# Second layer: half of a modulation group moves from attention to between the router's steps

## The chip, the cores and the metric

The kernel runs on one NeuronCore of a Trainium2 chip. The metric is the device time of one launch in microseconds (us). Engines are named as in the profile: PE (TensorE matmul), PEld (TensorE weight load), DVE (VectorE), ACT (ScalarE), POOL (GpSimd), SP (the queue that issues the weight loads).

## The reference, cut to what matters

Two decoder layers run over 288 tokens (256 of a prompt, 32 of eight sample sequences), width 1024, all in f32. Each layer turns a condition vector into six modulation vectors; the last two, `sc2` and `gt2`, are the group that the change splits. `sc2` is needed ahead of the router, `gt2` only after the experts.

```python
mod = jax.nn.silu(c) @ w_ada_l + b_ada_l                      # (1024) @ (1024 x 6144)
sh1, sc1, gt1, sh2, sc2, gt2 = split(mod, 6)
h = rms_norm(x, g_mix_l) * (1.0 + sc1) + sh1
mix, new_rows = mixer_block(h, ...)                           # two attentions, gates, projections, w_out
x = x + gt1 * mix
h = rms_norm(x, g_ffn_l) * (1.0 + sc2) + sh2
x = x + gt2 * hier_moe(h, ...)                                # router, then 32 experts, two per token
```

## The kernel before

All weights come from HBM as slabs of 1 MB (128 partitions x 2048 f32), in the order that `stream` lists, into a ring of 12 slots. SP walks that list and issues a slab when `w_free` says that the slot's last user is done; PE raises `w_free`. Eight further slabs of late experts go to spare memory (`extra`, L472), issued by SP at fixed places of the same list: five of them when the projections' slots are reused, one with the first out slot, the last two at the first expert's slots. The pages of the sample sequences' cache are issued by SP as well (L468).

A modulation group is one product of 9 conditions (padded to 32 rows) with a 1024 x 2048 matrix: eight slabs, one for each 128 rows k, and for each k four multiplies of 512 columns, each into its own strip of 32 partitions of one PSUM bank (`modulation`, L700). ACT copies the bank to `mraw` (`copy_out`, L1368), PE turns it by four transposes (`turn_modulation`, L744), and DVE adds the bias into `mod` (`add_bias`, L1602). In layer 1 the group 1 is done ahead of time and group 2 (`mod2`, its transposes `mt2`) stands in `BETWEEN`, at the last but one of the attention's steps: PE does the scores of unit 9, then mod2, then the transposes of unit 8's probabilities. ACT walks the same list, so its copy of mod2 stands ahead of its copies of unit 8's transposes and of unit 9's exponentials (L1467).

After attention come the projections and the output product (L662), then the router: DVE picks groups and experts step by step (L1817 to L1844), PE transposes the tokens (L1097, "hs" L1104 and L1107), counts the experts' tokens (L1118 to L1124, "rank") and gathers the tokens by one-hot products (L1149, L1154) that ACT drains (L1525). Between these steps layer 0 multiplies a group of the next layer (`next_modulation`, L712; ACT's copy at L1511; the transposes "next_t" between "rows", L1167, and the second half of the gather). Layer 1 has nothing to put there and issues two pairs of dummy multiplies (`keep_warm(2)`, L671). The PSUM banks of such jobs are given out in turn, four banks in the order of `plan`, so a job waits until the job four places ahead is drained.

Then each expert is three slabs: two for gate and up (L1180 for the first, L1237), one for down (L1225), with the transposes (L1246) and the combination (L1212, L1215) between. An expert's slots are freed when its products are done, and the first expert frees two (L1275).

Of the kernel before, what the change touches and what calls it, by code (L numbers as in the profile page):

```python
# [8 lines left out]
ALU = mybir.AluOpType  # L9
# [89 lines left out]
def plan(l):  # L99
# [20 lines left out]
    jobs += [f"h{n}" for n in range(4)] + ["hs", "rank"]  # L120
    jobs += [f"x{k}.0" for k in range(FAR, KD)] + ["rows"]
    if l + 1 < DEPTH:
        jobs += ["next_t"]
    jobs += [f"x{k}.1" for k in range(FAR, KD)]
# [17 lines left out]
def stream(l):  # L142
    dense = [(l, pair) for pair in range(P_QI, P_EXP)]
    if l:
        ahead = [(l, P_MOD1 + k) for k in range(KD)]
        dense = ahead[:EARLY] + dense[:1] + ahead[EARLY:] + [entry for entry in dense[1:] if entry not in ahead]
    if l + 1 < DEPTH:
        dense += [(l + 1, P_MOD0 + k) for k in range(KD)]
    return dense + [(l, P_EXP + j) for j in range(3 * N_EXP) if j not in APART]
# [85 lines left out]
def decoder_trunk(nc, wstream, small, consts, pages, page_table, x_in, c_in, gfin,  # L235
                  y_out, ka_out, kb_out, ki_out, vp_out, vs_out):
    with ExitStack() as ctx:
# [83 lines left out]
        drow = [hflat[:, (6 + i) * T:(7 + i) * T] for i in range(2)] + [pads[:, i * T:(i + 1) * T] for i in range(2)]  # L321
        rows4 = [sm[0:4, l, S_WR:S_WR + T] for l in range(DEPTH)]
        rows_dram = nc.dram_tensor("rows_of_tokens", [DEPTH, 4, T], F32, kind="Internal").ap()
        hit = [hflat[:, i * T:(i + 1) * T] for i in range(2)]
# [61 lines left out]
        counted = Signal(sem("counted"), 1)  # L386
        next_done = Signal(sem("next_done"), (1, 0))
        next_kept = Signal(sem("next_kept"), (1, 0))
        normed = Signal(sem("normed"), (KD // 2, KD))
# [68 lines left out]
        def _(sp):  # L458
# [33 lines left out]
            for i, (l, pair) in enumerate(STREAM):  # L492
# [26 lines left out]
                if i >= RING:  # L519
                    sp.wait_ge(w_free, i - RING + 1)  # L520
                sp.dma_start(ring[:, i % RING, :], wstream[l * PAIRS + pair]).then_inc(w_in[i % RING], 16)

# [98 lines left out]
        def _(pe):  # L621
# [23 lines left out]
            for l in range(DEPTH):  # L645
# [48 lines left out]
                def modulation(r, of, name):  # L694

                    ps = job(name)
                    for k in range(KD):
                        w = weights((P_MOD0, P_MOD1, P_MOD2)[r] + k, of)
                        for c in range(4):
                            last = mm(ps[32 * c:32 * c + 32, :], sc[:, k, :], w[:, c * 512:(c + 1) * 512],  # L700
                                      start=(k == 0), stop=(k == KD - 1), skip_group_check=True)
                        if k < KD - 1:
                            last.then_inc(w_free, 1)
                    filled(last, name)
                    free_after(name)

                def next_modulation(part):
# [27 lines left out]
                def turn_modulation(raw, name):  # L735
# [5 lines left out]
                    else:  # L741
                        banks.wait_drained(pe, l, raw)
                    for j in range(4):
                        last = nc.tensor.transpose(ps[:, j * 128:(j + 1) * 128], mraw[:, j * 128:(j + 1) * 128], ident)  # L744
                    filled(last, name)
# [364 lines left out]
                if l + 1 < DEPTH:  # L1110
                    next_modulation(range(NEXT_EARLY))

                else:
                    keep_warm(2)

# [13 lines left out]
                else:  # L1129
                    keep_warm(2)  # L1130

# [3 lines left out]
                def gather(hf, k0):  # L1135
# [3 lines left out]
                    for c in range(4):  # L1139
                        if k0 == 0 and hf:  # L1140
                            far_kept.wait(pe, l, c + 1)
                        if k0 == 0 and hf == 0 and c == FAR - 1 and l + 1 < DEPTH:
                            next_kept.wait(pe, l)
# [24 lines left out]
                filled(last, "rows")  # L1168
                if l + 1 < DEPTH:
                    turn_modulation("next", "next_t")  # L1170
                gather(1, 0)
# [181 lines left out]
        def _(a):  # L1353
# [11 lines left out]
            for l in range(DEPTH):  # L1365
# [8 lines left out]
                def between(names):  # L1374
                    for name in names:
# [3 lines left out]
                        elif name[:3] == "mod":  # L1379
                            copy_out(name, mraw[:, :], banks.ap(l, name))  # L1380

# [125 lines left out]
                route.wait(a, l, R_GAP)  # L1507
                rexp.up(act(dest[:, 6, :], dest[:, 5, :], ACT.Exp))
                if l + 1 < DEPTH:
                    next_done.wait(a, l)  # L1510
                    next_kept.up(act(mraw[:, :], pzs[:, :], ACT.Copy))  # L1511
                rexp.wait(a, l)
                act(stat[:, 0, 0:1], stat[:, 0, 0:1], ACT.Silu).then_inc(silu_set, 1)
# [52 lines left out]
        def _(d):  # L1566
# [14 lines left out]
            for l in range(DEPTH):  # L1581
# [16 lines left out]
                def add_bias(r, of, name):  # L1598
# [5 lines left out]
                        banks.ap(l, name).rearrange("p (j c n) -> p c j n", j=4, c=4)[:, :, :, 0:NCOND],  # L1604
                        bc(sm[:, of, S_BA + r * 16:S_BA + (r + 1) * 16].rearrange("p (c j) -> p c j", c=4).unsqueeze(3), shape),
                        ALU.add), l, name)
                    banks.wait_drained(d, l, name)
# [123 lines left out]
                for u, (br, tb, pair) in enumerate(UNITS):  # L1731
# [27 lines left out]
                    for j in range(n):  # L1759
                        soft.up(V.tensor_scalar(s[:, j, :], s[:, j, :], stat[:, 3, j:j + 1], None, ALU.mult))  # L1760
                add_bias(2, l, "mt2")
                gain(1, l, S_GF, SC2)
# [144 lines left out]
                if l + 1 < DEPTH:  # L1907
                    add_bias(0, l + 1, "next_t")
                    gain(0, l + 1, S_GM, SC1)

                d.wait_ge(rows_spread, (l + 1) * (16 * 2))
# [191 lines left out]
```

## Time and profile before

| | us |
|---|---|
| median of 3 runs | 1030.97 (1030.39 to 1032.67) |
| the profiled execution | 1030.78 |
| its span | 1029.0 |
| PE busy | 936.7 (91%) |
| DVE busy | 380.1 (37%) |
| ACT busy | 293.8 (29%) |
| DMA | 320.04 MB, mean 311 GB/s |

The span is cut into 40 slices of 25.7 us on the page; layer 1's attention, projections and router are slices 24 to 32 and its experts the slices behind. PE is busy in the records nearly all the time, which says little: the chain of waits and the timeline of a stretch tell whether another engine waits for it there.

### The profile page before, as it was taken

What the parts mean: (1) busy time and instruction counts of PE and PEld (TensorE: products, weight loads), DVE (VectorE), ACT (ScalarE), POOL (GpSimd) and SP (SyncE); (2) the same over time, 40 slices, a digit from 0 to 9 for tenths busy, and PEclk for the clock granted to TensorE, in tenths of its full rate; (3) what the DMA queues carried; (4) which work ended last, traced back from release to release, by engine and by line L of the source; (5) the groups of instructions that cost most, each with busy time, mean ns of one, the idle gap of its engine ahead of it and who ended that gap; (6) DMA issues with size and microseconds to landing.
All of it is one profiled execution on the core that took longest, in us unless ns stands there. A gap on an engine that the chain in (4) does not pass through costs nothing.

```text
span 1029.0 us, 22410 instructions
## 1 busy us (share of the span) xinstructions
PE 936.7 (91%) x7790; PEld 590.8 (57%) x7791; DVE 380.1 (37%) x1086; ACT 293.8 (29%) x685; POOL 71.8 (7%) x146
## 2 busy tenths in 40 slices
PE   5899999899989997878999999999999999788896
PEld 3677777377854443434456777766786454343443
DVE  3138632223361332323342484242327133222334
ACT  2245656410132110111144356561014211110112
POOL 1012000000100000000002110000010000000000
PEclk9999999999999999999999999999999999999999
DMA  9988233999397999999998942269732599999991
GB/s 345 375 295 355 90 121 98 388 421 418 116 377 264 421 422 421 420 402 418 422 420 288 422 164 85 90 236 420 300 124 82 212 420 422 422 421 411 414 422 72
DMA packets 71694, 320.04 MB, mean 311 GB/s; under 512 B 6298, under 2 KB 32354, under 8 KB 35650
## 3 DMA queue, kind: packets, MB, share of 16 engines
q1 hardware_dynamic: 68800, 314.86, 76.9%
q10 hardware_dynamic: 2690, 3.70, 1.1%
q8 instruction: 56, 0.92, 0.4%
q0 software_dynamic: 128, 0.40, 0.1%
q14 instruction: 20, 0.16, 0.0%
HBM read 316.42 MB, written 2.52 MB: 310 GB/s over the span
## 4 chain that ended last, share of the span: by engine, by line
PE 70%; DMA 12%; ACT 6%; DVE 5%; issue 4%; SPq 2%; POOLq 0%; POOL 0%; ACTq 0%; DVEq 0%; PEldq 0%
PE ps L662 22%; DMA ring<-wstream 12%; PE ps L1237 9%; PE ps L810 6%; PE ps L1212 5%; PE ps L1246 5%; PE ps L1225 5%; PE ps L1149 3%; PE ps L1215 3%; SPq L481 2%; PE ps L875 1%; ACT work L1467 1%; PE ps L700 1%; DVE work L1683 1%; DVE top L1682 1%
## 5 line engine op out<-in xcount | busy, mean ns | idle before, releaser
L1237 PE MATMUL ps<-ring,h 128*32 128x512 f32 x896 | 114.8, 621 | 21.9 <-DMA ring<-wstream 14.6
L662 PE MATMUL ps<-h,ring 128*128 128x288 f32 x512 | 131.0, 409 | 1.0 <-ACT work L1378 1.0
L662 PE MATMUL ps<-work,ring 128*128 128x288 f32 x512 | 128.2, 409 | 0.0
L662 PEld LDWEIGHTS ps<-h,ring 128*128 128x128 f32 x512 | 94.9, 190 | 28.7 <-issue 4.0
L662 PEld LDWEIGHTS ps<-work,ring 128*128 128x128 f32 x512 | 96.0, 190 | 25.4
L1539 ACT ACTIVATE mraw<-ps 128x512 f32<-128x512 f32 x64 | 38.2, 597 | 240.8 <-PE ps L1237 240.3
L1921 DVE SCALAR_TENSOR_TENSOR h<-pads,rms,h 128x288 f32<-128x288 f32 x128 | 60.7, 516 | 93.1 <-issue 93.1
L1246 PEld LDWEIGHTS ps<-fold,mraw 128*128 128x128 f32 x512 | 61.9, 191 | 53.6 <-ACT mraw L1539 46.3
L1246 PE MATMUL ps<-fold,mraw 128*128 128x32 f32 x512 | 68.8, 278 | 23.3 <-PE ps L1225 19.1
L1929 DVE COPY yb<-ps 128x256 f32<-128x256 f32 x64 | 27.2, 425 | 167.4 <-PE ps L1225 167.4
L810 PE MATMUL ps<-h,ring 128*128 128x288 f32 x352 | 87.8, 408 | 0.3 <-ACT work L1407 0.3
L1212 PE MATMUL ps<-h,yb 32*128 32x256 f32 x1024 | 76.1, 400 | 3.9 <-issue 2.8
L810 PEld LDWEIGHTS ps<-h,ring 128*128 128x128 f32 x352 | 66.1, 190 | 21.6 <-issue 2.9
L1237 PEld LDWEIGHTS ps<-ring,h 128*32 128x32 f32 x896 | 22.9, 111 | 83.9 <-issue 56.4
L1225 PE MATMUL ps<-ring,cnt 128*32 128x256 f32 x960 | 63.3, 381 | 0.0
L1225 PEld LDWEIGHTS ps<-ring,cnt 128*32 128x32 f32 x960 | 31.0, 110 | 49.7 <-issue 39.2
L611 POOL COPY h<-work 128x256 f32 x64 | 26.1, 407 | 435.1 <-PE ps L1237 356.3
L1212 PEld LDWEIGHTS ps<-h,yb 32*128 32x128 f32 x1024 | 47.4, 184 | 10.4 <-issue 4.4
L1541 ACT ACTIVATE cnt<-ps 128x64 f32<-128x64 f32 x64 | 14.3, 224 | 110.6 <-PE ps L1246 110.6
L1927 DVE TENSOR_TENSOR h<-h 128x288 f32<-128x288 f32 x64 | 29.4, 459 | 38.9 <-PE ps L1215 38.6
L1215 PE MATMUL ps<-yb,h 32*32 32x256 f32 x512 | 41.2, 387 | 2.2 <-issue 2.2
L1495 ACT ACTIVATE work<-x 128x288 f32<-128x288 f32 x16 | 7.1, 444 | 123.9 <-DVE x L1792 123.9
(262 smaller groups left out, 1021.8 us busy)
## 6 DMA issues: line engine op xcount, KB each, us to landing
ring<-wstream SPq DMA_DIRECT2D x264, 1024.0 KB, 14.2
work<-wstream SPq DMA_DIRECT2D x16, 1024.0 KB, 14.7
work<-wstream SPq DMA_DIRECT2D x16, 512.0 KB, 11.6
work<-pages SPq DMA_DIRECT2D x32, 192.0 KB, 3.3
work<-pages SPq DMA_DIRECT2D x32, 128.0 KB, 2.2
x<-x_in SPq DMA_DIRECT2D x1, 1152.0 KB, 5.3
out_y<-h ACTq DMA_DIRECT2D x4, 288.0 KB, 2.1
cs<-consts SPq DMA_DIRECT2D x1, 834.0 KB, 10.0
```

Of the source, the lines that this page charges most:

```text
L662: last = mm(out, w[:, (k0 + k) * stride:(k0 + k) * stride + 128], rhs(k), start=(k == 0), stop=(k == n - 1))
L810: last = mm(ps[:, 0:T], w[:, t * 1024 + k * 128:t * 1024 + (k + 1) * 128], h[:, k, :], start=(k == 0), stop=(k == KD - 1))
L1149: mm(outs[c][:, 0:T], hrow[:, tb, (k0 + c) * 128:(k0 + c + 1) * 128], sel[:, tb, part], start=(tb == 0), stop=False, skip_group_check=True)
L1212: mm(zbanks[c][:, i * NP:(i + 1) * NP], yb[32 * c:32 * c + 32, i * 128:(i + 1) * 128], comb[32 * c:32 * c + 32, 0:NP], start=False, stop=l ...
L1215: last = mm(pzs[32 * c:32 * c + 32, 0:256], comb[32 * c:32 * c + 32, NP:T], yb[32 * c:32 * c + 32, :], start=False, stop=last_one, skip_gr ...
L1225: last = mm(py[32 * c:32 * c + 32, 0:256], hdn[:, f, :], w[:, f * D + c * 256:f * D + (c + 1) * 256], start=(f == 0), stop=(f == 1), skip_ ...
L1237: last = mm(pgu[32 * c:32 * c + 32, :], xs[:, k, :], w[:, c * 512:(c + 1) * 512], start=(k < 4), stop=(k >= 4), skip_group_check=True)
L1246: last = mm(pgut[:, i * BLK:(i + 1) * BLK], gu[:, i * 128:(i + 1) * 128], fold[:, :], start=True, stop=True)
L1539: act(gu, pgu[:, :], ACT.Copy).then_inc(gu_kept, 1)
L1921: V.scalar_tensor_tensor(hit[i], drow[2 + i], slot[:, bass.ds(at, 1)], drow[i], ALU.is_equal, ALU.mult).then_inc(hits, 1)
L1927: V.tensor_tensor(comb, hit[0], hit[1], ALU.add).then_inc(comb_ready, 1)
L1929: V.tensor_copy(yb[:, :], py[:, 0:256]).then_inc(y_kept, 1)
```

## The change

In layer 1 the eight slabs of group 2 are loaded as half slabs: a ring slot holds the `sc2` half of two k, or the `gt2` half of two k. Only the four slots of the `sc2` half stay where they were in the stream; the four of the `gt2` half come behind the output product's slabs, ahead of the experts. mod2 in attention multiplies 256 columns for each k and strip instead of 512 and turns two blocks instead of four. The `gt2` half is multiplied into the bank `pzs` in place of the two `keep_warm(2)`, four k at each place; ACT copies it (to a part of layer 0's router weights, no longer needed), PE turns it by two transposes (`late_t`) and DVE adds the bias. Layer 0 is unchanged.

```diff
 def plan(l):
-    jobs += [f"x{k}.0" for k in range(FAR, KD)] + ["rows"]
-    if l + 1 < DEPTH:
-        jobs += ["next_t"]
+    jobs += [f"x{k}.0" for k in range(FAR, KD)] + ["rows", "next_t" if l + 1 < DEPTH else "late_t"]
     jobs += [f"x{k}.1" for k in range(FAR, KD)]
 def stream(l):
-    dense = [(l, pair) for pair in range(P_QI, P_EXP)]
+    dense = [(l, pair) for pair in range(P_QI, P_EXP) if l + 1 < DEPTH or not P_MOD2 + KD // 2 <= pair < P_MOD2 + KD]
...
-    if l + 1 < DEPTH:
-        dense += [(l + 1, P_MOD0 + k) for k in range(KD)]
+    dense += [(l + 1, P_MOD0 + k) for k in range(KD)] if l + 1 < DEPTH else [(l, P_MOD2 + KD // 2 + i) for i in range(KD // 2)]
...
+        late_raw = sm[:, 0, 0:256]
...
-                sp.dma_start(ring[:, i % RING, :], wstream[l * PAIRS + pair]).then_inc(w_in[i % RING], 16)
+                if l == DEPTH - 1 and P_MOD2 <= pair < P_MOD2 + KD:
+                    half, two = divmod(pair - P_MOD2, KD // 2)
+                    first = l * PAIRS + P_MOD2 + 2 * two
+                    sp.dma_start(ring[:, i % RING, :].rearrange("p (k c) -> p k c", k=2),
+                                 wstream[first:first + 2, :, half * D:(half + 1) * D].rearrange("k p c -> p k c")).then_inc(w_in[i % RING], 16)
+                else:
+                    sp.dma_start(ring[:, i % RING, :], wstream[l * PAIRS + pair]).then_inc(w_in[i % RING], 16)
...
                 def modulation(r, of, name):
                     ps = job(name)
+                    if r == 2 and of == DEPTH - 1:
+                        half_modulation(ps, 0, range(KD), lambda last: filled(last, name))
+                        free_after(name)
+                        return
...
+                def half_modulation(ps, half, part, used):
+                    for k in part:
+                        w = weights(P_MOD2 + half * KD // 2 + k // 2)[:, (k % 2) * D:(k % 2 + 1) * D]
+                        for c in range(4):
+                            last = mm(ps[32 * c:32 * c + 32, 0:256], sc[:, k, :], w[:, c * 256:(c + 1) * 256],
+                                      start=(k == 0), stop=(k == KD - 1), skip_group_check=True)
+                        if k % 2 and k < KD - 1:
+                            last.then_inc(w_free, 1)
+                        elif k == KD - 1:
+                            used(last)
+
+                def late_modulation(part):
+                    def used(last):
+                        next_done.up(last)
+                        next_done.wait(pe, l)
+                        pe.sem_inc(w_free, 1)
+                    half_modulation(pzs, 1, part, used)
...
-                    for j in range(4):
-                        last = nc.tensor.transpose(ps[:, j * 128:(j + 1) * 128], mraw[:, j * 128:(j + 1) * 128], ident)
+                    halved = l == DEPTH - 1 and name in ("mt2", "late_t")
+                    src = late_raw if name == "late_t" else mraw
+                    for j in range(2 if halved else 4):
+                        last = nc.tensor.transpose(ps[:, j * 128:(j + 1) * 128], src[:, j * 128:(j + 1) * 128], ident)
...
                 else:
-                    keep_warm(2)
+                    late_modulation(range(KD // 2))
                 ps = job("rank")
...
                 else:
-                    keep_warm(2)
+                    late_modulation(range(KD // 2, KD))
...
-                        if k0 == 0 and hf == 0 and c == FAR - 1 and l + 1 < DEPTH:
+                        if k0 == 0 and hf == 0 and c == FAR - 1:
                             next_kept.wait(pe, l)
...
-                if l + 1 < DEPTH:
-                    turn_modulation("next", "next_t")
+                turn_modulation("next", "next_t" if l + 1 < DEPTH else "late_t")
...
-                            copy_out(name, mraw[:, :], banks.ap(l, name))
+                            n = 256 if l == DEPTH - 1 and name == "mod2" else 512
+                            copy_out(name, mraw[:, 0:n], banks.ap(l, name)[:, 0:n])
...
+                next_done.wait(a, l)
                 if l + 1 < DEPTH:
-                    next_done.wait(a, l)
                     next_kept.up(act(mraw[:, :], pzs[:, :], ACT.Copy))
+                else:
+                    next_kept.up(act(late_raw, pzs[:, 0:256], ACT.Copy))
                 rexp.wait(a, l)
                 act(stat[:, 0, 0:1], stat[:, 0, 0:1], ACT.Silu).then_inc(silu_set, 1)
...
-                add_bias(2, l, "mt2")
+                if l + 1 < DEPTH:
+                    add_bias(2, l, "mt2")
+                else:
+                    add_half_bias(0, "mt2")
...
                 if l + 1 < DEPTH:
                     add_bias(0, l + 1, "next_t")
                     gain(0, l + 1, S_GM, SC1)
+                else:
+                    add_half_bias(1, "late_t")
```

`add_half_bias` is `add_bias` over half the columns. The signals `next_done` and `next_kept` now count one in both layers.

## Rows read from the trace of the kernel before

**Rows 1.** The page, its first line

```profile
span 1029.0 us, 22410 instructions
```

**Rows 2.** Chain of waits, layer 1: start us, length us, engine, line, records

```profile
690.80 7.05 PE ps L700 x64
...
698.47 1.04 ACT work L1368 x2
...
708.34 37.06 PE ps L662 x152
```

**Rows 3.** Timeline there: start us, us, engine, line, [idle before <-releaser]

```profile
694.60 0.17 DVE L1750 TENSOR_SCALAR stat<-stat 128x2 f32<-128x2 f32 x1
...
697.87 0.60 ACT L1368 ACTIVATE mraw<-ps 128x512 f32<-128x512 f32 x1 [6.00 <-PE ps L700]
...
700.78 0.38 ACT L1368 ACTIVATE work<-ps 128x256 f32<-128x256 f32 x1 [0.24 <-PE ps L987]
```

**Rows 4.** Chain of waits through layer 1's router

```profile
779.96 1.91 PE ps L671 x4
...
783.07 0.58 PE ps L1124 x4
...
786.47 4.12 PE ps L1149 x16
...
796.63 0.50 PE ps L1167 x3
797.13 4.08 PE ps L1149 x16
```

**Rows 5.** Chain of waits in layer 1's experts, one expert's gate/up and down

```profile
820.19 1.85 PE ps L1237 x16
822.04 0.91 PE ps L1225 x16
```

**Rows 6.** Timeline of layer 1's router

```profile
781.18 0.26 DVE L1844 TENSOR_TENSOR work<-work 128x96 f32<-128x96 f32 x1
...
781.56 0.34 PEld L1118 LDWEIGHTS ps<-work,cs 128*128 128x128 f32 x2 [0.52 <-issue]
...
791.37 1.68 ACT L1525 ACTIVATE work<-ps,mod 128x288 f32<-128x288 f32 x4 [7.82 <-PE ps L1154]
...
796.08 1.68 ACT L1525 ACTIVATE work<-ps,mod 128x288 f32<-128x288 f32 x4 [3.04 <-PE ps L1154]
```

**Rows 7.** Chain of waits, layer 0's router, where next_modulation and next_t stand

```profile
289.04 5.33 PE ps L712 x48
294.39 0.61 ACT mraw L1511
295.00 0.24 issue
...
305.40 0.50 PE ps L1167 x3
...
306.49 3.88 PE ps L1149 x16
```

**Rows 8.** Windows: engines' busy us, last PEclk, DMA share, GB/s

```profile
607.00:690.00 83.00, 81.25 (x540) 59.89 (x548) 35.69 (x97) 51.47 (x115) 1.67 (x8) 1.00 0.34 118
...
776.00:778.00 2.00, 2.00 (x11) 2.00 (x10) 1.71 (x11) 1.29 (x2) 0.00 (x0) 0.50 0.89 377
...
784.00:806.00 22.00, 20.39 (x99) 13.38 (x97) 10.65 (x37) 5.03 (x12) 0.00 (x0) 1.00 0.09 30
...
814.00:816.00 2.00, 2.00 (x14) 0.48 (x9) 0.00 (x0) 0.00 (x0) 0.00 (x0) 0.50 1.02 385
```

**Rows 9.** Timeline, start of layer 1's experts: SP's issues, PE's first products, its waits

```profile
810.77 181.56 SPq L521 DMA_DIRECT2D ring<-wstream  x76
...
812.68 3.56 PE L1237 MATMUL ps<-ring,h 128*32 128x512 f32 x16 [1.70 <-POOL h L611]
...
911.05 1.06 PE L1237 MATMUL ps<-ring,h 128*32 128x512 f32 x8 [1.32 <-DMA ring<-wstream]
```

More of the change, by code:

```diff
@@ L386, in decoder_trunk @@
         counted = Signal(sem("counted"), 1)
-        next_done = Signal(sem("next_done"), (1, 0))
-        next_kept = Signal(sem("next_kept"), (1, 0))
+        next_done = Signal(sem("next_done"), 1)
+        next_kept = Signal(sem("next_kept"), 1)
         normed = Signal(sem("normed"), (KD // 2, KD))
@@ L1605, in add_bias, with add_half_bias @@
                         bc(sm[:, of, S_BA + r * 16:S_BA + (r + 1) * 16].rearrange("p (c j) -> p c j", c=4).unsqueeze(3), shape),
+                        ALU.add), l, name)
+                    banks.wait_drained(d, l, name)
+                def add_half_bias(half, name):
+                    first = (SC2, GT2)[half]
+                    banks.wait_full(d, l, name)
+                    banks.done(V.tensor_tensor(
+                        mod[:, first:first + KD, :].rearrange("p (c j) n -> p c j n", c=4),
+                        banks.ap(l, name)[:, 0:256].rearrange("p (j c n) -> p c j n", j=2, c=4)[:, :, :, 0:NCOND],
+                        bc(sm[:, l, S_BA + first:S_BA + first + KD].rearrange("p (c j) -> p c j", c=4).unsqueeze(3), [128, 4, 2, NCOND]),
                         ALU.add), l, name)
```

## The prediction

> **What bounds the kernel now.** I read the page first, for the span [rows 1], and then windows by stage: the weight stream moves 118 GB/s under attention and hardly anything under the gathers [rows 8], but paces the experts (below). So the bound differs by stage, and shares of the whole span say nothing about this change. Next I read the chain of waits from the second layer's last attention units on. There the reader is to see the modulation multiply itself on the chain, 7.05 us, and behind it on ScalarE its own copy-out and only then the two copies that stand ahead of the softmax's exponentials [rows 2, 3]. From 705 to 773 us the chain is TensorE's dense products almost without a break: rows 2 show one piece of 37.06 us, and the output product follows in the same way. Whatever arrives earlier at 705 us therefore arrives earlier at 773 us.
>
> The timeline says what else could hold that place. VectorE had the maxima of the last unit at 694.60 + 0.17 = 694.77 us; ScalarE then sat 6.00 us and was released by the modulation multiply, not by VectorE [rows 3]. So PE is what ends last here. In the router VectorE's one-hot and slot steps lead; PE fills the gaps with dummy multiplies (`keep_warm`, L671) [rows 4, 6]. In the expert stage SP issues 76 slabs from 810.77 us on, and PE waits for a slab once an expert from 873.79 us on, 1.3 us or less each time; the last of six such rows stands [rows 9]. That stage is paced by DMA, but DMA restarts only when the first expert frees slots, so it moves with the router's end.
>
> **The change part by part.** Each multiply in the code is two records. Before, mod2 of layer 1 is 64 records of 512 columns, in sixteen groups of four (one for each 32-column strip): 7.05 / 16 = 0.441 us a group [rows 2]. The experts' down product has the same shape with 256 columns: 16 records, four groups, take 0.91 us, so 0.228 us a group; the 512-column product beside it takes 1.85 / 4 = 0.463 [rows 5].
>
> 1. *Attention, half the columns.* 16 x 0.228 = 3.64 us instead of 7.05: **3.41 us off the chain**. Next late is VectorE's 694.77 us. The new multiply ends at 690.80 + 3.64 = 694.44 and the two copies take 1.04 us [rows 2], so even without the transposes between them the exponentials start no earlier than 695.5: VectorE has 0.7 us of cover or more and the whole saving passes. The copy-out falls from 0.60 to about 0.38 us (a 128x256 copy, [rows 3]), but the next copy needs those transposes, so I count 0, at most 0.1. Two transposes fewer (mt2) and a smaller bias add count 0: their result is wanted only after the projections have begun.
>
> 2. *Router, first half (four k).* It takes 8 x 0.228 = 1.82 us where the two dummies took 1.91 [rows 4]. The cover is VectorE: its one-hot ends at 781.18 + 0.26 = 781.44 and PE resumed at 781.56 [rows 6]. Cost 0; a gain is limited to the same 0.1 us.
>
> 3. *Router, second half.* From 783.07 + 0.58 = 783.65 on, 1.82 us, so to 785.47. New behind it are TensorE's wait for its own last product and ScalarE's copy of `pzs`, which gather's fourth bank needs before any gather product starts. In layer 0 that same chain shows 0.06 us from product to copy and 0.24 us from copy to gather [rows 7]: 785.47 + 0.06 + 0.38 + 0.24 = 786.15 us, and VectorE's selection lets gather start at 786.47 [rows 4]. Cost 0 with 0.3 us of cover; without it, every 0.1 us counts in full. On ScalarE the Silu table load queues behind the copy, and gather's first drain, its next user, is 5 us later, at 791.37 [rows 6].
>
> 4. *late_t.* Two transposes between "rows" and the second gather, on the chain. Layer 0 has four there: from the rows transposes to the end of the next 16 gather products it takes 306.49 + 3.88 - 305.40 = 4.97 us [rows 7], layer 1 takes 797.13 + 4.08 - 796.63 = 4.58 [rows 4]. Four cost 0.39, two **0.20 us**; the ends are 0.1 and 0.59 (306.49 - 305.90, all four on layer 0's chain). Its bank is that of x5.0, which ScalarE drains second of four copies (1.68 us from 796.08, so 796.9 [rows 4, 6]), before the rows transposes end at 797.13. The last gather banks now wait for VectorE's rows copy and the half bias (some 798 us), needed at 801.9.
>
> 5. *The stream.* Bytes and issues stay the same. Four half-slab loads become due later, projections and out earlier; DMA runs at 118 GB/s in 607 to 690 us [rows 8], so 4 KB pieces cost nothing there. SP passes three things in a new order: the five spare slabs now come before expert slab 0 rather than slab 4, the value pages before the second out slab, and the last four ring slabs wait for the late half's slots (about 781 to 786 us) with the sixth spare slab behind them. That is five slabs, 12 us at the pace of the experts (181.56 / 76 = 2.4 us a slab, [rows 9]), into a stretch where DMA is at 0.09 of its time for 22 us [rows 8]. Nobody waits for them before 810.77. Cost 0; a slab left over at the restart would cost those 2.4 us.
>
> Sum: -3.41 + 0.20 = -3.2 us. The profiled execution took 1030.78 us (span 1029.0 and 1.78 around it), 0.19 below the median of the three, so the forecast is 1030.78 - 3.2 = **1027.6 us**.
>
> What the groups show is that halving the columns halves the time (0.463 to 0.228 us). The Trainium skill, TensorE: Matmul & The Clock Gate, section Back-to-back issue gap, speaks against that: it states a sustained spacing of 81 ns a multiply for 128 columns and 131 ns for 512. Between them lies an estimate of 98 ns for 256, 0.39 us a group, by which the time would be some 1032.4 us. The rows of the same shape disagree, so its rule is kept as the third rival only.
>
> **The rivals.**
> - *The clock.* The granted clock is 1.2 GHz in 776 to 778 us, after TensorE had done small products (route logits and square sums), and again in 814 to 816, after idle time in front of the second expert [rows 8, 9], 2.4 elsewhere in the windows shown. The first is hidden behind VectorE's steps. The second stretches 16 products to 3.56 us where others take 1.85 [rows 5, 9], and the slots that feed DMA come late by that much. Shifted work can lose it or find another where PE leads: 1.7 us either way, 1025.9 or 1029.3. Taking the dummies out should not matter: layer 0 has the same kind of product there (L712), and its 48 keep 0.444 us a group [rows 7]. Chances 0.08 and 0.16.
> - *Something else takes the place of mod2,* or the second half lies on the path instead of in the dummies' place: 3.64 + 0.20 - 3.41 = +0.4 us, so 1031.2; partly so, between. For it speaks that PE does work in 20.39 of 22 us there [rows 8]; against it, that the dummies stand on the chain already [rows 4]. Chance 0.07.
> - *Slower: a floor per multiply.* If 256 columns cost as much as 512, attention saves nothing, the first half adds 3.53 - 1.91 = 1.6, the second ends 1.4 us behind the selection, and late_t adds 0.2: 1034.0. With g us a group, 7.05 - 16g is saved against (8g - 1.91) + (8g - 2.14) + 0.20 added, so it is slower from g = 0.34 on. The bounds are 0.228 (L1225) and 0.441 (mod2 itself); I take the former, the same shape, same strips, same ring. Chance 0.05.
> - *Slower: the refill.* If the late half's slots came free later than 810.77 - 12, so after about 798 us, slabs would be missing when the experts restart DMA, 2.4 us each: the second one makes it slower, 1027.6 + 4.8 = 1032.4. Against it stand the 12 us between that point and the 786 us above. Chance 0.04.
>
> **How the numbers follow.** The forecast has the remaining 0.60, as 1026.6 to 1028.6. A measurement of this kernel can tell some 0.2%, 2.06 us, from no change, so faster means below 1028.9. Faster: forecast and clock lost, 0.68, and a little of the clock found, 0.70. Slower: the last two and a little, 0.10. Within: 0.20. The range takes in the forecast and both clock cases, 0.84: 1025.7 to 1029.7.
>
> **What would show it.** Right: mod2 in layer 1 near 3.6 us; the exponentials behind it start 3.4 us earlier; the projections still one piece of 37 us; two late pieces of 1.8 us and PE resuming within 0.1 us of the one-hot; gather released by VectorE, not by the copy of `pzs`; 0.2 us between rows and gather; 76 slabs from the restart, which lies 3.2 us earlier. Wrong: groups near 0.4 us, gather released by ScalarE, PE waiting for a ring slab before 860 us, or a fall of the clock inside 690 to 806 us.

## The result, and the profile after

| | before | changed |
|---|---|---|
| median of 20 runs each (us) | 1034.57 (1030.32 to 1038.06) | 1030.53 (1024.68 to 1035.29) |
| ratio, 95% interval | | 0.9954 (0.9939 to 0.9968) |
| the profiled execution, its span | 1030.78, 1029.0 | 1031.89, 1030.1 |
| PE instructions of the matmul kind | 7790 | 7846 |

By the ratio the change takes 4.7 us off (3.3 to 6.3); the two medians lie 4.0 apart. The forecast was 1027.6 us, range to 1029.7: the time lies 0.8 us above the range, the gain by the ratio 1.5 us above the forecast gain. Both misses have to be explained, and they have different causes.

Chain of waits of the changed kernel through layer 1's attention, router and first experts (start us, length us, engine, line, records); L721 is now mod2, L667 the dense products, L1156 the end of "rank", L1181 the gather, L1199 "rows", L776 the transposes `late_t`, L1268 an expert's gate/up:

```profile
696.67 3.59 PE ps L721 x64
700.26 0.60 PE ps L994 x4
700.88 1.09 ACT work L1399 x2
701.97 1.04 ACT work L1499 x4
...
710.79 37.06 PE ps L667 x152
...
785.41 0.58 PE ps L1156 x4
...
788.81 4.12 PE ps L1181 x16
...
798.97 0.50 PE ps L1199 x3
799.47 0.37 PE ps L776 x2
799.84 3.88 PE ps L1181 x16
...
815.22 3.46 PE ps L1268 x16
...
829.30 1.18 issue
...
836.25 1.27 issue
```

Beside [rows 2, 4]: mod2 takes 3.59 us instead of 7.05; from its start to that of the projections it is 14.12 us instead of 17.54 (-3.42); the projections are one piece of 37.06 as before; from "rows" to the end of the next 16 gather products it is 803.72 - 798.97 = 4.75 us instead of 4.58. The two lines "issue" at the bottom had no counterpart at that place before; they matter below.

Timeline of the same kernel's router, beside [rows 4, 6]:

```profile
780.56 1.91 PE L721 MATMUL ps<-ring,sc 128*32 128x256 f32 x32
...
783.57 0.26 DVE L1892 TENSOR_TENSOR work<-work 128x96 f32<-128x96 f32 x1
783.94 0.30 PEld L1150 LDWEIGHTS ps<-work,cs 128*128 128x128 f32 x2 [1.95 <-issue]
...
785.90 1.93 PE L721 MATMUL ps<-ring,sc 128*32 128x256 f32 x32
...
787.90 0.39 ACT L1545 ACTIVATE sm<-ps 128x256 f32<-128x256 f32 x1 [3.64 <-PE ps L721]
...
788.81 4.12 PE L1181 MATMUL ps<-h,work 128*128 128x288 f32 x16 [0.97 <-DVE h L1922]
...
813.14 174.78 SPq L526 DMA_DIRECT2D ring<-wstream  x76
```

The late halves take 1.91 and 1.93 us, where the dummies took 1.91; PE resumes 0.11 us behind the one-hot (0.12 before); the gather is released by VectorE's selection, and ScalarE's copy had ended at 788.29, so the cover is 788.81 - 788.29 - 0.24 = 0.28 us. The last line is the surprise: SP issues its 76 slabs in 174.78 us, where it took 181.56 [rows 9].

To see where the time lies I cut each profile at two products of layer 1: the first of mod2, and the first of the first expert. "Stretch" is the time between them, "stage" that from the second to the end of the span. Each kernel has three profiles (the changed one's in the runs `after`, `again`, `after_c`, the other's in `before`, `before_again`, `before_c`):

| us | up to mod2 | stretch | stage | span |
|---|---|---|---|---|
| before | 690.73, 694.34, 692.23 | 115.88, 116.18, 115.75 | 222.39, 222.98, 224.52 | 1029.0, 1033.5, 1032.5 |
| changed | 696.60, 695.94, 692.03 | 112.53, 112.81, 112.54 | 220.97, 220.45, 220.53 | 1030.1, 1029.2, 1025.1 |
| difference of the means | +2.4 | -3.31 | -2.65 | -3.5 |

The stretch gains what was forecast. The stage, of which I said that it "moves with the router's end", gets 2.65 us shorter. The first column has none of the moved multiplies in it and varies by some 4 us between executions of one kernel: profiles alone can't give the difference of the times.

### The profile page after: what moved, and what is told of

It is laid out like the page before. It is cut to its first block, busy times and chain, and to the rows that moved or that the text cites. A ratio compares the mean times of both kernels' runs of the same rounds, so it can differ in the third digit from the quotient of the medians.

```text
span 1030.1 us, 22527 instructions
## 1 busy us (share of the span) xinstructions
PE 943.8 (92%) x7846; PEld 594.8 (58%) x7847; DVE 379.8 (37%) x1087; ACT 293.8 (29%) x686; POOL 72.0 (7%) x146
## 4 chain that ended last, share of the span: by engine, by line
PE 72%; DMA 12%; ACT 6%; DVE 5%; issue 3%; SPq 1%; POOLq 0%; POOL 0%; ACTq 0%; DVEq 0%; PEldq 0%
PE ps L667 22%; DMA ring<-wstream 11%; PE ps L1268 10%; PE ps L842 6%; PE ps L1243 5%; PE ps L1277 5%; PE ps L1256 5%; PE ps L1181 3%; PE ps L1246 3%; PE ps L816 2%; PE ps L907 1%; ACT work L1499 1%; DMA work<-wstream 1%; DVE work L1728 1%; DVE top L1727 1%
## 5 line engine op out<-in xcount | busy, mean ns | idle before, releaser
L1268 PE MATMUL ps<-ring,h 128*32 128x512 f32 x896 | 118.7, 637 | 19.5 <-DMA ring<-wstream 12.6
L667 PE MATMUL ps<-h,ring 128*128 128x288 f32 x512 | 131.0, 409 | 1.0 <-ACT work L1409 1.0
L667 PE MATMUL ps<-work,ring 128*128 128x288 f32 x512 | 128.2, 409 | 0.0
L667 PEld LDWEIGHTS ps<-h,ring 128*128 128x128 f32 x512 | 94.9, 190 | 28.7 <-issue 4.0
L667 PEld LDWEIGHTS ps<-work,ring 128*128 128x128 f32 x512 | 96.0, 190 | 25.4
L1268 PEld LDWEIGHTS ps<-ring,h 128*32 128x32 f32 x896 | 23.4, 113 | 84.4 <-issue 60.0
L1256 PE MATMUL ps<-ring,cnt 128*32 128x256 f32 x960 | 65.5, 388 | 0.0
```

The lines of the kernel that those rows point to most:

```text
L667: last = mm(out, w[:, (k0 + k) * stride:(k0 + k) * stride + 128], rhs(k), start=(k == 0), stop=(k == n - 1))
L1256: last = mm(py[32 * c:32 * c + 32, 0:256], hdn[:, f, :], w[:, f * D + c * 256:f * D + (c + 1) * 256], start=(f == 0), stop=(f == 1), skip_ ...
L1268: last = mm(pgu[32 * c:32 * c + 32, :], xs[:, k, :], w[:, c * 512:(c + 1) * 512], start=(k < 4), stop=(k >= 4), skip_group_check=True)
```

## The experiments

**Is the gain attention's half?** The changed kernel again, and the kernel before with mod2 of 256 columns alone (layer 1's second half of `gt2` is left out):

```diff
-                            last = mm(ps[32 * c:32 * c + 32, :], sc[:, k, :], w[:, c * 512:(c + 1) * 512],
+                            last = mm(ps[32 * c:32 * c + 32, 0:n], sc[:, k, :], w[:, c * n:(c + 1) * n],
```

> The changed kernel as it is, for the profile of another execution and as the yardstick of this call. Theory A (half the columns): the stretch from the start of layer 1's mod2 multiply to the first expert product is 112.5 us (112.53 in the first profile, 115.88 before), the rest of the gain measured over 20 runs (4.7 us in all) is the draw of the clock, so the time lies 3.2 us below before, ratio about 0.997. Theory B (the dummies): some 1.5 us more than that come from the dummy multiplies taken out. Theory C (the restart): some 1.4 us more come from the experts' stage, so from the first expert product to the end this execution again takes about 221 us where before took 222.3.

> The kernel before with one part of the change alone: mod2 of layer 1 multiplies, copies, turns and adds 256 columns instead of 512, from whole slabs as before; the dummies and the stream stay. The other half (gt2 of layer 1) is left out of the computation. Theory A: mod2 takes 3.6 us, the stretch from mod2's start to the first expert product 112.4 us (115.88 - 3.41 or 3.5), the time is that of the changed kernel less 0.2 us. Theories B and C: the stretch is the same but the time is some 1.5 us above that of the changed kernel.

Again 0.9952 (0.9934 to 0.997); attention's half alone 0.9964 (0.9943 to 0.9986), stretch 112.76 us, stage 220.44. So the stretch's 3.3 us are attention's. Its stalls (below) stood where the kernel before has them; its stage was short all the same. In that profile the clock did not fall behind the first expert (first down product 7.8 us behind the first expert product, 9.4 before), which is the likely reason; no run shows it alone.

**Do the dummies matter?** The kernel before without them, and the changed kernel with both pairs kept:

```diff
-                else:
-                    keep_warm(2)
```

> The kernel before without the two pairs of dummy multiplies in layer 1's router, nothing in their place. Theory A: VectorE leads there, so the stretch from mod2's start to the first expert product stays within 0.2 us of 115.88 and the time is that of before. Theory B: the time falls by some 1.5 us. A third possibility, that the dummies hold the clock up: the granted clock falls to 1.2 GHz in the gathers and the stretch grows by 1 to 3 us.

> The changed kernel with the two pairs of dummies kept as well, each ahead of its part of the late half (the second pair into another bank). Theory A: the places were filled by the dummies and hold no more than one of the two. The first pair pushes the rank products 0.5 us behind VectorE's one-hot (1.9 us where the clock falls on the transposes before), the second pushes the copy of the late half to about 2.1 us behind VectorE's selection; the stretch is 114.5 to 115.5 us, and gather is released by ScalarE. If the places had room for both, the stretch stays at 112.5 us.

Without dummies: 1.0019 (1.0004 to 1.0034), stretch 119.13 us. Windows of that kernel, then of the kernel before (`before_c`; busy us of each engine, last three columns granted clock, DMA share, GB/s):

```profile
784.00:788.00 4.00, 1.16 (x5) 1.06 (x5) 2.90 (x10) 0.00 (x0) 0.00 (x0) 0.50 0.00 0
788.00:792.00 4.00, 4.00 (x10) 2.77 (x10) 3.78 (x11) 0.00 (x0) 0.00 (x0) 0.54 0.00 0
```

```profile
784.00:788.00 4.00, 2.96 (x12) 1.61 (x12) 3.07 (x12) 0.80 (x2) 0.00 (x0) 1.00 0.00 0
788.00:792.00 4.00, 4.00 (x20) 2.88 (x20) 3.81 (x10) 0.00 (x0) 0.00 (x0) 1.00 0.02 4
```

With little to do ahead of the gather PE has 1.2 GHz in it, and the first 16 gather products take 6.16 us instead of 4.12. So the dummies help to hold the clock, and the late half does the same work in their place. They don't hold it always: in `before_again` it was 0.50 in 788 to 790 us, on the second pair itself, which took 3.32 us (the stretch was 116.18 us).

With both kept the ratio is 0.9971 (0.9955 to 0.9987) and the stretch 116.14 us, 3.6 longer, where 114.5 to 115.5 was expected. Both places then outlast VectorE. In that kernel's chain the first place has dummies and late half, up to 787.88 us:

```profile
784.11 1.91 PE ps L676 x4
786.02 1.86 PE ps L726 x32
...
794.22 4.11 PE ps L1188 x16
```

VectorE's one-hot had ended at 785.61 us, so the first place costs some 2.1 us; part of that is the clock, which was 0.66 and 0.50 in 780 to 784 us, on the transposes ahead. In the second place ScalarE's copy ends at 793.97 us and the gather starts 0.24 us behind it, while the first selection step, which the gather waits for, was done at 792.54 us (its timeline):

```profile
792.02 0.52 DVE L1929 SCALAR_TENSOR_TENSOR h<-cs,dest,h 128x288 f32<-128x288 f32 x1
...
793.58 0.39 ACT L1552 ACTIVATE sm<-ps 128x256 f32<-128x256 f32 x1 [7.39 <-PE ps L726]
```

That is some 1.5 us more. (The profile puts the gather's wait down to a later VectorE step, which ended at 794.21 us.) There was room for one of the two, as the prediction had it; its cover is indeed small.

**Why is the stage shorter?** In every profile PE stops a few times in the experts without a releaser; the profile marks such a stall "issue". The kernel before (`before_c`), timeline of PE behind expert 19's down product, and what its DMA queues moved in 940 to 941 us (queue, kind: packets, MB, share):

```profile
940.50 0.63 PE L1215 MATMUL ps<-yb,h 32*32 32x256 f32 x7
943.02 0.62 PE L1215 MATMUL ps<-yb,h 32*32 32x256 f32 x1 [1.89 <-issue]
943.57 3.34 PE L1237 MATMUL ps<-ring,h 128*32 128x512 f32 x16
```

```profile
q1 hardware_dynamic: 56, 0.40, 96.4%
q8 instruction: 1, 0.02, 6.9%
```

The changed kernel (`after_c`), behind expert 2's down product, and its queues in 830 to 831 us:

```profile
831.03 0.61 PE L1246 MATMUL ps<-yb,h 32*32 32x256 f32 x2
833.19 0.73 PE L1246 MATMUL ps<-yb,h 32*32 32x256 f32 x6 [1.55 <-issue]
833.85 3.46 PE L1268 MATMUL ps<-ring,h 128*32 128x512 f32 x16
```

```profile
q1 hardware_dynamic: 67, 0.43, 101.6%
q8 instruction: 1, 0.02, 6.3%
```

The same product is cut in two, an instruction packet is on its way while the weights take the DMA engines' whole time, and the next gate/up runs at the lower clock (3.34 and 3.46 us, where 1.92 is usual). In layer 1 of `before_c` such packets come at 812 to 840 us and at 920 to 968, none between: the program loops over four experts at a time up to expert 16, has 17 to 19 written out, and loops again, so PE meets new code in the first pass of each loop only. A packet alone does not stop PE: in this profile none of the five at 812 to 840 us did, and the last four of them met DMA engines as full (share 0.97 to 1.07 in their microseconds). Why one stops PE and another does not is open.

Where a stall falls decides its price. As I read it, an early stall only lets the stream run ahead in the ring, and PE has caught up with it again by expert 15 or 16; a late one (experts 18 to 23, where the eight spare slabs are in already and PE, not the stream, sets the pace) is not covered that way. At the end of the stage the changed kernel (`after_c`) waits for the stream, the kernel before (`before_c`) doesn't:

```profile
995.33 1.06 PE L1268 MATMUL ps<-ring,h 128*32 128x512 f32 x8 [1.33 <-DMA ring<-wstream]
...
1002.77 1.06 PE L1268 MATMUL ps<-ring,h 128*32 128x512 f32 x8 [1.32 <-DMA ring<-wstream]
```

```profile
998.01 1.92 PE L1237 MATMUL ps<-ring,h 128*32 128x512 f32 x16
1003.76 1.92 PE L1237 MATMUL ps<-ring,h 128*32 128x512 f32 x16
```

The theory (D in the expectations): the number of PE instructions ahead of a layer's experts sets where the stalls fall; the change adds 56 pairs of a weight load and a matmul. The rival: the late slots or SP's new order. First the kernel before with the dummies as strips of the late half's shape on constants (56 pairs more, stream untouched), then the reverse, the changed kernel with two dummies and two single-strip multiplies in each late place (8 pairs more; most of layer 1's second half of `gt2` is left out):

```diff
-                    keep_warm(2)
+                    for k in range(4):
+                        for c in range(4):
+                            mm(pzs[32 * c:32 * c + 32, 0:256], ident[:, 32 * c:32 * c + 32], cs[:, 0:256],
+                               start=True, stop=True, skip_group_check=True)
...
-                    half_modulation(pzs, 1, part, used)
+                    for _ in range(2):
+                        mm(pgu[:, :], ident, cs[:, 0:512], start=True, stop=True, skip_group_check=True)
...
+                        if k % 2:
+                            last = mm(pzs[0:32, 0:256], sc[:, k, :], w[:, 0:256], start=(k == 1), stop=(k == KD - 1), skip_group_check=True)
```

> The kernel before with each pair of dummies in layer 1's router replaced by dummies in the shape of the late half (16 multiplies of 256 columns in four strips, on constants): PE has as many instructions ahead of the experts as in the changed kernel, and nothing else of the change. Theory A with the draw only: the stretch stays at 115.9 us, the experts' stage at 222 us, the time is that of before. Theory D: the stretch stays at 115.9 us, but PE's stalls without a releaser move from experts 18 to 23 to experts 3 to 6, the experts' stage takes 220 to 221 us, and the time is some 1.4 us below before. Theory C (the order of the stream makes the experts faster): the stage stays at 222 us.

> The changed kernel, but each of the two late places holds two full dummy multiplies (into another bank) and only two single-strip multiplies of the late half; the rest of the second layer's gt2 product is left out. TensorE then has about as many multiplies ahead of the second layer's experts as the kernel before, where the changed kernel has some 50 pairs more. Attention keeps its half modulation. Theory D (where TensorE's stalls without a releaser fall among the experts hangs on how many TensorE instructions ran before): stretch from mod2 to the first expert product 112.5 to 112.8 us, as in the changed kernel; the stalls back at experts 18 to 23; the last down product about 205 us behind the first expert product where the changed kernel has 202.7 to 203.6; the time about 2 us above the changed kernel, ratio to the kernel before some 0.997. Rival (the expert stage is shorter because its weights' stream starts otherwise, from the late slots or the new order on SP): stalls stay at experts 3 to 6, last down product at 203, ratio 0.995.

> The changed kernel once more, for its profile. If layer 0's expert stage is longer in the changed kernel by itself, its last down product comes again 209 us or more behind its first expert product; if that is the spread from one execution to the next, it comes anywhere between 204.5 and 210. The second layer: 112.5 to 112.9 us from mod2 to the first expert product, stalls at experts 3 to 6, last down product 202.5 to 203.6.

> The kernel before once more, for its profile. 115.9 to 116.2 us from mod2 to the first expert product of the second layer, stalls at experts 18 to 23, last down product 205.5 us behind it. Layer 0's last down product 204.5 to 206.4 us behind its first expert product, or up to 210 if that is only spread.

Then the extra pairs at the program's start, where PE waits for weights, far from router and stream (7, 14 or 28 multiplies of two pairs at each of two waits):

```diff
+                        if p == 0 and k in (2 * slabs, 3 * slabs):
+                            for _ in range(14):
+                                mm(pzs[0:32, 0:64], ident[:, 0:32], cs[:, 0:64], start=True, stop=True, skip_group_check=True)
```

> The kernel before with 28 pairs of small TensorE instructions more (14 one-strip multiplies of 64 columns on constants) at the program's start, where TensorE waits 1.5 us for each of two weight pieces; nothing else changes. Theory D (the number of TensorE instructions ahead sets where the stalls without a releaser fall): the stalls of the second layer's experts, and layer 0's too, stand one or several experts from where the kernel before has them (19 to 23 in both layers), and the stage's length moves with them by up to 2 us. Rival (it is the router's change in the second layer): stalls at experts 18 to 23 and last down product 205 to 207 us behind the first expert product, as before. Stretch from mod2 to the first expert product 115.8 to 116.2 us by both.

> The same with 56 pairs, the number by which the changed kernel exceeds the kernel before. Theory D: the second layer as in the changed kernel, stalls at experts 3 to 6, last down product 202.5 to 203.6 us behind the first expert product where the kernel before has 205 to 207; layer 0's stalls moved as well, to a place not known beforehand; time 2 us or more below the kernel before, ratio 0.998 or lower. Rival (the router's change does it): no move, ratio 1.000.

> The same with 112 pairs. Theory D with places that move step by step: the stalls of the second layer stand elsewhere again than in the kernel with 56 pairs, one to three experts earlier or at another place altogether. Theory D with a jump that does not come again: as with 56 pairs. Rival: as the kernel before, ratio 1.000. The pieces at the start may cost 0.3 us where they outlast the wait for the weights.

> The changed kernel with the same 56 pairs at the start. Theory D step by step: the second layer's stalls leave experts 3 to 6, and the last down product may come later than the 202.5 to 203.6 us of the changed kernel; layer 0's stalls move as they do in the kernel before with 56 pairs. Theory D with a jump that does not come again, and the rival: the second layer as in the changed kernel. Stretch from mod2 to the first expert product 112.5 to 112.9 us; ratio to the kernel before 0.994 to 0.997.

> The kernel with half the modulation in attention and with two dummies and two single-strip multiplies in each late place (most of the second layer's gt2 product is left out), with 56 pairs of small TensorE instructions more at the program's start. Theory D: stretch from mod2 to the first expert product 112.5 to 113.1 us as without them; stalls early (experts 2 to 6) in both layers; last down products 202.5 to 204 us behind the first expert product in both, where the kernel without the pairs had 205.2 in layer 0 and 206.6 in the second layer; the time 2 to 4 us below that kernel, ratio to the kernel before 0.9935 to 0.9955, against 0.9974 without the pairs. If the count were not what moves them, no change: 0.9974.

Measured (pairs more than in the kernel before; "late" is experts 18 to 23, "early" 2 to 6; last down product in us behind the layer's first expert product):

| kernel | ratio, interval | pairs ahead, layer 0 / 1 | stalls, layer 0 / 1 | last down, layer 0 | layer 1 |
|---|---|---|---|---|---|
| before, three profiles | 1 | 0 / 0 | late / late | 204.5, 206.4, 206.0 | 205.6, 205.6, 207.4 |
| changed, three profiles | 0.9954 | 0 / 56 | late / early | 209.6, 209.6, 204.9 | 203.6, 202.7, 203.2 |
| `strip_dummies` | 0.997 (0.9953, 0.9987) | 0 / 56 | late / early | 205.3 | 203.1 |
| `short_late` | 0.9974 (0.9958, 0.9989) | 0 / 8 | late / late | 205.2 | 206.6 |
| `start28p` | 0.9993 (0.9977, 1.001) | 28 / 28 | late / late | 207.3 | 205.6 |
| `start56p` | 0.9981 (0.9962, 1.0) | 56 / 56 | early / early | 203.1 | 202.4 |
| `start112p` | 0.9989 (0.9971, 1.0007) | 112 / 112 | late / late | 206.1 | 203.6 |
| `after_start56p` | 0.9976 (0.9956, 0.9996) | 56 / 112 | early / late | 204.0 | 205.1 |
| `short_start56p` | 0.9952 (0.9934, 0.9971) | 56 / 64 | early / early | 204.3 | 203.4 |

The count alone moves the stalls, in either layer, and back again: early at 56 and 64, late at 0, 8, 28 and 112. The profiles outside the table agree: in layer 1 late in `attn_half` and `no_dummies` (2 and 8 pairs fewer), early in `both` (64 more) and in the four runs of the next part (56 more, or a few beyond that). "Early" has one exception: in nine of eleven such profiles layer 1 has a further stall, of 0.9 to 1.2 us, at expert 17. The rival falls: `strip_dummies` and `start56p` touch neither the late slots nor SP's order, and `short_late`, which has both, has late stalls. Layer 0, untouched in the changed kernel, follows in `start56p`:

```profile
336.20 0.62 PE L1218 MATMUL ps<-yb,h 32*32 32x256 f32 x4 [1.83 <-issue]
343.55 0.71 PE L1215 MATMUL ps<-h,yb 32*128 32x256 f32 x7 [1.78 <-issue]
```

Over all profiles layer 1's last down product comes at 202.4 to 203.6 us with early stalls (eleven, mean 203.0) and at 203.6 to 207.4 with late ones (nine, mean 205.3): 2.3 us. The stalls over 0.4 us of one stage add up to 2.3 to 5.3 us where early and to 2.9 to 6.4 where late. So part of the 2.3 us may be their length and not their place; but the early ones leave the last down product within 1.2 us, whatever they add up to. `before_c` (207.4) lies outside what was expected of it.

In times the effect is blurred: `start56p` gains 2.0 us (0 to 3.9), less than its two stages together (about 6 against the mean of the kernel before). Its profile is of the fastest of its twelve executions, 1027.33 us, where their median is 1030.19. `start28p` and `start112p` can't be told from no change. In `after_start56p` a stall fell elsewhere, into mod2 itself:

```profile
693.40 2.13 PE L721 MATMUL ps<-ring,sc 128*32 128x256 f32 x33
697.81 1.93 PE L721 MATMUL ps<-ring,sc 128*32 128x256 f32 x31 [2.28 <-issue]
```

which with layer 1's late stalls leaves half of the change's gain. The expectation had the late stalls as possible, but not this one: the stretch was 116.79 us, where 112.5 to 112.9 stood.

**Is there a better version?** The changed kernel with more of layer 0's next modulation ahead of "rank"; the same with one dummy behind the first expert's transposes, where the clock falls (3.46 us for 1.92 in the chain above); the dummy alone; and the pair once more:

```diff
-NEXT_EARLY = 2
+NEXT_EARLY = 4
...
                     turn(pe.snap(seen, min_val=0, max_val=200))
+                    mm(pgu[:, :], ident, cs[:, 0:512], start=True, stop=True, skip_group_check=True)
```

> The changed kernel with four instead of two of the next layer's eight slabs multiplied ahead of the rank products in layer 0's router. There the gather waited for ScalarE's copy of that sum (layer 0: one-hot's start 286.63, gather 295.24 us, 8.61 us apart) while VectorE's selection was done near 291.9. Expected: rank products 0.2 us later, gather 1.5 us earlier against the one-hot (7.1 us apart), the time 1.5 us below the changed kernel. If ScalarE's copy is not what gather waits for, no change.

> early4, and one dummy multiply of 512 columns in both layers behind the first expert's transposes, where PE idles until GpSimd has staged the second expert's tokens. Expected: the granted clock no longer falls on the second expert (its 16 gate/up products take 1.9 instead of 3.5 us), the first three slots come free 1.7 us earlier, and the experts' stage gets up to 1.5 us shorter in each layer: 2 to 4 us below the changed kernel with early4's share. If the fall has another cause, or DMA does not need those slots, no more than early4.

> The changed kernel with one 512-column dummy multiply more behind the first expert's transposes, in both layers; nothing earlier in the router is moved. If the clock's fall at the restart of the weight stream is what it takes away: the second expert's gate/up products at 2.4 GHz (1.85 us and not 3.5), first down product about 7.6 us behind the first expert product in the second layer instead of 9.4, and the time 1.5 to 2.5 us below the changed kernel: ratio to the kernel before about 0.993. Rival (the gain of the run with the early load came from the earlier load): ratio 0.995 to 0.996. If the stream's pace sets the end of the stage, the early slots are worth less than the 1.8 us.

> The changed kernel with NEXT_EARLY = 4 and one 512-column dummy multiply behind the first expert's transposes, once more. If its lead over the changed kernel is real: ratio to the kernel before 0.9915 to 0.994, second expert's gate/up products at full clock in both layers, first down product 7.4 to 7.8 us behind the first expert product. If its first figure came from the spread from one execution to the next: 0.9945 to 0.996, as the changed kernel, and as the run with the dummy alone (0.9959).

Ratios 0.9965 (0.9946 to 0.9983), 0.993 (0.9907 to 0.9953), 0.9959 (0.994 to 0.9978), 0.9962 (0.9943 to 0.998). The 0.993 did not come again; none is shown to beat the changed kernel. In `early4` the gather came no earlier against the one-hot in layer 0 (8.7 us apart, as in the changed kernel), because the rank products began 2.2 us behind the one-hot's start and not 0.45. The dummy held the clock at layer 1's second expert in two of three profiles (first down product at 7.8 us; the clock fell at 827 us instead), not in the third (9.4). That third profile, `warm_only`, shows the small cover giving way: the granted clock was 0.52 in 784 to 788 us, and its timeline has

```profile
783.19 2.76 PE L721 MATMUL ps<-ring,sc 128*32 128x256 f32 x32
...
786.63 3.70 PE L1181 MATMUL ps<-h,work 128*128 128x288 f32 x7 [0.68 <-ACT sm L1546]
```

the second late half slow and the gather released by ScalarE's copy, some 0.5 us later than VectorE's step would have let it start; the stretch was 116.81 us. More of the loss is the clock itself: these 16 gather products took 6.26 us, and it fell at 702 to 706 us as well.

## Why the prediction missed

1. *The base.* The sum stands on one execution of 1030.78 us, and I noted only that it is 0.19 below the median of three. Those three (1030.39 to 1032.67) were at the low end of what the kernel does: over 20 runs 1030.32 to 1038.06, median 1034.57. From that median the same sum gives 1031.4, 0.8 above what was measured; that this is so near is in part luck, as the sum also lacks the expert stage (5). This step put the time out of the range: it was given ends for the clock at two places of this change, and none for the level.
2. *Attention.* Forecast 3.41 us off, measured 3.42 from mod2 to the projections. The rival of a floor per multiply falls: 3.59 / 16 = 0.224 us a group against the estimate of 0.39 that I had worked out from the Trainium skill, TensorE: Matmul & The Clock Gate, Back-to-back issue gap.
3. *The two late halves.* 1.91 and 1.93 us against 1.82; PE resumes 0.11 us behind the one-hot, as said; cover 0.28 against 0.3. (From product to copy [rows 7] show 0.02 us, not 0.06.) That the cover is real and no larger is shown by `both` and by `warm_only`. The rival "something else takes the place" did not occur in the changed kernel's profiles.
4. *late_t.* 0.17 us against 0.20.
5. *The stream.* No PE wait for a slab before 860 us, and the refill rival did not occur. But "it moves with the router's end" is the step that failed here: I counted the expert stage as shifted whole, and it lost 2.65 us (2.3 in the mean of all profiles), because 56 more PE pairs ahead of it moved PE's stalls from where they cost to where the stream covers them; that the count moves them is shown, how the place makes the price is argued. "Paced by DMA" held only in part: in the kernel before PE waits for no slab behind 911.05 us [rows 9], so in the 100 us from there to the last down product PE sets the pace, and its stalls count. That kernel shows them as "issue" in its chain; I read past them:

```profile
940.64 2.17 issue
...
961.23 2.08 issue
```

6. *The clock.* "Taking the dummies out should not matter" holds only with the reason that stood behind it, that products of the same kind take their place: with nothing there the stretch is 3.25 us longer. Between 692 and 808 us the granted clock fell nowhere in the first profile of the changed kernel and in `after_c`, and at 776 to 780 us in `again` (as in [rows 8]), with 0.3 us of difference in the stretch; `warm_only`, and `after_start56p` with a fall at 704 to 712 us, show that it can cost more.

So the gain is -3.3 of stretch and some -2.3 of stage, together -5.6, inside the measured 3.3 to 6.3; the forecast of -3.2 lies just outside. Each part alone shows in the times as well: 0.9974 in `short_late` (attention's half, late stalls) and 0.997 in `strip_dummies` (early stalls, attention as before). Open: the last down product of layer 0 in the changed kernel came at 209.6 us in two profiles and at 204.9 in the third, and in the kernel before at 204.5 to 206.4, with the same PE work in both. In `attn_half`, `no_dummies`, `both`, `strip_dummies` and `short_late`, which leave layer 0 alone too, it came at 204.6 to 207.3; I did not find whether the spread is the same. The level of single executions is not explained either.

## What to carry to other kernels

Forecast a ratio or a difference, and take the base from many runs: the change was worth 4.7 us, the kernel's own spread 7.7. Read "issue" stalls of PE as work with a place: here they stood beside instruction packets under a full weight stream, up to 3.0 us each, and 56 pairs of instructions added far ahead moved them into or out of cover, so an edit's gain may grow or shrink with the next edit. Dummies that hold the clock may go only where other multiplies take their place.

## What was not expected of the hardware

- PE stalls of up to 3.0 us at an instruction packet under full DMA load, in layer 0, layer 1 and, in `after_start56p`, in attention. The Trainium skill, Runtime: NRT & Kernel Launch, section Instruction fetch mechanics, states that instructions come in blocks of 16 KiB, 256 instructions, and that the cost of crossing a boundary is mostly hidden. The packets here agree in size: the page of the kernel before counts 56 of them for 0.92 MB, 16.4 KB each, and `start112p`, with 112 pairs (224 records) more, has one more on its page:

```profile
q8 instruction: 57, 0.93, 0.4%
```

That the stalls are back in their places at 112 pairs fits a period of that size. Not all of them were hidden while the DMA engines were full; four in layer 1 of `before_c`, at 819 to 840 us, were. That the packet is what PE waits for is argued from their coincidence; no run took the packets away.
- The dummies help to hold the clock of what follows: without four dummy records in each of two places the gather began at 1.2 GHz and took 6.16 us for 4.12, and the kernel's ratio was 1.0019 (1.0004 to 1.0034). With them the clock could still fall there (`before_again`, 0.50 in 788 to 790 us).
